# Two decoder blocks on one core: attention heads issued in pairs, the start of the kernel reordered

## The diff under test

Scores of the heads (block 1 softmax, stick-breaking) are issued for two heads at once, the first product of both, then the second of both; so are the value products (also of the forgetting attention). Two banks of PSUM take the pair's scores, the rotary products go to bank 7, and the levels of the linear attention now come ahead of the transposes. In the stick-breaking attention `wt` is no longer written early, and waits are put where a pair needs them. At the start, the second half of x is loaded ahead of the first constants; the first slab is rounded, its remainder made, and multiplied in two halves of its columns; four of six zero products ahead of it go.

```diff
@@ -240,7 +240,7 @@
         for i, n in enumerate(IN1):
             tenant(n, i % 2)
         for n in ("mq0", "mk0", "mq1", "mk1"):
-            tenant(n + "r", 2)
+            tenant(n + "r", 7)
         for L in GLA_LEVELS:
             for par in range(2):
                 tenant(f"lev{L}_{par}", 3 + par)
@@ -249,7 +249,7 @@
         for j in range(2):
             tenant(f"gs{j}", 4 - j)
         for hh in range(MOBA_H):
-            tenant(f"ms{hh}", 5)
+            tenant(f"ms{hh}", 2 if hh % 2 else 5)
             tenant(f"mt{hh}", 6)
             if hh % 2 == 0:
                 tenant(f"mo{hh // 2}", 7)
@@ -410,20 +410,13 @@
                     (dst[:, :, GATE_RANK:].rearrange("p k (a b) -> p k a b", a=4)[:, :, :, 0:2],
                      small[:, :, GATE_RANK:].rearrange("p k (a b) -> p k a b", a=4))]
 
-        def pv_signal(hh):
-
-            name = f"mo{hh // 2}" if hh < 8 else f"fo{(hh - 8) // 2}"
-            return fills(name) if hh % 2 else (s("pv_first"), 1)
-
         def pv_done(hh):
-            name = f"mo{hh // 2}" if hh < 8 else f"fo{(hh - 8) // 2}"
-            return full(name) if hh % 2 else (s("pv_first"), hh // 2 + 1)
-
-        def stick_signal(i):
-            return fills(f"so{i // 2}") if i % 2 else (s("stick_first"), 1)
-
-        def stick_done(i):
-            return full(f"so{i // 2}") if i % 2 else (s("stick_first"), i // 2 + 1)
+
+            return full(f"mo{hh // 2}" if hh < 8 else f"fo{(hh - 8) // 2}")
+
+        def column_half(t, c):
+
+            return t.rearrange("p (k c) -> p k c", k=KT)[:, :, c * P:(c + 1) * P]
 
         def halves(ap):
 
@@ -437,8 +430,7 @@
 
             for tt in range(TT):
                 sp.dma_start(h[:, tt, :], x_in[tt * P:(tt + 1) * P, :]).then_inc(s(f"x{tt}_in"), 16)
-                if tt == 0:
-                    sp.dma_start(cst[:, 0:C_FIRST], cst_in[:, 0:C_FIRST]).then_inc(s("cst_first_in"), 16)
+            sp.dma_start(cst[:, 0:C_FIRST], cst_in[:, 0:C_FIRST]).then_inc(s("cst_first_in"), 16)
             sp.dma_start(vec[:, 0:V_FIRST], vec_in[:, 0:V_FIRST]).then_inc(s("vec_first_in"), 16)
             sp.dma_start(raw[:, 0, :], slabs_in[0]).then_inc(raw_full[0], 16)
             for j in range(1, RAW):
@@ -584,7 +576,10 @@
             for dst, src in small_parts(smh):
                 act.activation(dst, src, ACT.Copy).then_inc(s("small_hi"), 1)
             norm_turned(0)
-            rnd(0)
+            act.wait_ge(raw_full[0], 16)
+            for c in range(2):
+                act.activation(column_half(hiw[:, 0, :], c), column_half(raw[:, 0, :], c), ACT.Copy)\
+                   .then_inc(*((s("half_hi"), 1) if c == 0 else (hi_made, 1)))
             rnd(1)
             rnd(2)
 
@@ -780,15 +775,17 @@
 
                 if i >= 2:
 
-                    act.wait_ge(*stick_done(i - 2))
+                    act.wait_ge(s("stick_soft"), i - 1)
                 act.wait_ge(*given_back(f"ss{i}"))
                 me.step(act, act.activation(ea[i % 2], zs[i % 2], ACT.Abs))
-                me.step(act, act.activation(wt[i % 2], ea[i % 2], ACT.Exp, scale=-1.0))
-                act.activation(ea[i % 2], wt[i % 2], ACT.Ln, bias=1.0).then_inc(s("stick_ln"), 1)
+                me.step(act, act.activation(ea[i % 2], ea[i % 2], ACT.Exp, scale=-1.0))
+                act.activation(ea[i % 2], ea[i % 2], ACT.Ln, bias=1.0).then_inc(s("stick_ln"), 1)
 
             def stick_b(i):
 
                 act.wait_ge(*given_back(f"sr{i}"))
+                if i >= 2:
+                    act.wait_ge(*full("so0"))
                 act.activation(wt[i % 2], zs[i % 2], ACT.Exp).then_inc(s("stick_w"), 1)
 
             def fox_square(j):
@@ -963,7 +960,11 @@
             for (dst, src), (hi, _) in zip(small_parts(sml), small_parts(smh)):
                 dve.tensor_tensor(dst, src, hi.bitcast(F32), ALU.subtract).then_inc(s("small_lo"), 1)
             norm_turned(0)
-            res(0)
+            for c in range(2):
+                dve.wait_ge(*((s("half_hi"), 1) if c == 0 else (hi_made, 1)))
+                dve.tensor_tensor(column_half(low[:, 0, :], c), column_half(raw[:, 0, :], c),
+                                  column_half(hiw[:, 0, :], c).bitcast(F32), ALU.subtract)\
+                   .then_inc(*((s("half_lo"), 1) if c == 0 else (lo_made, 1)))
             dve.memset(onesT, 1.0).then_inc(s("ones_made"), 1)
             res(1)
             res(2)
@@ -1180,6 +1181,8 @@
             def stick_soft(i):
 
                 dve.wait_ge(s("stick_ln"), i + 1)
+                if i >= 2:
+                    dve.wait_ge(*full(f"sr{i - 2}"))
                 dve.scalar_tensor_tensor(out=Lt[i % 2], in0=zs[i % 2], scalar=0.0, in1=ea[i % 2], op0=ALU.max,
                                          op1=ALU.add).then_inc(s("stick_soft"), 1)
 
@@ -1385,6 +1388,15 @@
                                    xlo[:, kt, :], kt == 0, kt == KT - 1)
                 return mm
 
+            def feature_half(o, n, c):
+
+                hi, lo = slab_views(n, KT)
+                cc_ = slice(c * P, (c + 1) * P)
+                for kt in range(KT):
+                    mm = three(o[:, c * T:(c + 1) * T], hi[:, kt, cc_], lo[:, kt, cc_], xhi[:, kt, :], xlo[:, kt, :],
+                               kt == 0, kt == KT - 1)
+                return mm
+
             def token_major(o, n):
 
                 hi, lo = slab_views(n, KT)
@@ -1428,8 +1440,11 @@
             turn(0)
             small_product("gg", slice(0, 128), 0)
             take_bank(pe, "gq")
-            keep_clock("gq", 6)
-            project("in1", "gq", feature_major)
+            keep_clock("gq", 2)
+            pe.wait_ge(s("half_lo"), 1)
+            feature_half(bank("gq"), AT[("in1", "gq")], 0)
+            pe.wait_ge(lo_made, 1)
+            feature_half(bank("gq"), AT[("in1", "gq")], 1).then_inc(*fills("gq"))
 
             take_bank(pe, "z")
             pe.wait_ge(s("vec_first_in"), 16)
@@ -1475,13 +1490,17 @@
                   .then_inc(*fills(name + "r"))
 
             pe.wait_ge(s("cst_rest_in"), 16)
-            def softmax_scores(i, name):
-                take_bank(pe, name)
-                o = bank(name)
-                r, c = slice(64 * (i % 2), 64 * (i % 2) + 64), i // 2
-                pe.wait_ge(s("roped"), 2 if i < 4 else 4)
-                pe.matmul(o[:, 0:P], qT[r, c, 0:P], kT[r, c, 0:P], start=True, stop=True)
-                pe.matmul(o[:, P:3 * P], qT[r, c, P:T], kT[r, c, :], start=True, stop=True).then_inc(*fills(name))
+            def softmax_scores(p):
+
+                pair = [(bank(f"ms{i}"), slice(64 * (i % 2), 64 * (i % 2) + 64)) for i in (2 * p, 2 * p + 1)]
+                for i in (2 * p, 2 * p + 1):
+                    take_bank(pe, f"ms{i}")
+                pe.wait_ge(s("roped"), 2 if p < 2 else 4)
+                for o, r in pair:
+                    pe.matmul(o[:, 0:P], qT[r, p, 0:P], kT[r, p, 0:P], start=True, stop=True)
+                for i, (o, r) in enumerate(pair):
+                    pe.matmul(o[:, P:3 * P], qT[r, p, P:T], kT[r, p, :], start=True, stop=True)\
+                      .then_inc(*fills(f"ms{2 * p + i}"))
 
             def turn_probs(hh, name, pex):
 
@@ -1491,21 +1510,20 @@
                     mm = pe.transpose(bank(name)[:, j * P:(j + 1) * P], pex[hh % 2][:, j * P:(j + 1) * P], ident)
                 mm.then_inc(*fills(name))
 
-            def values(i, hh, turned, name, pt, v0, v1, ready, signal=None):
-
-                if i % 2 == 0:
-                    take_bank(pe, name)
-                pe.wait_ge(*ready)
-                r = slice(64 * (i % 2), 64 * (i % 2) + 64)
-                pe.matmul(bank(name)[r, 0:T], v0, pt[:, 0:T], start=True, stop=False)
-                mm = pe.matmul(bank(name)[r, P:T], v1, pt[:, T:T + P], start=False, stop=True)
-                return mm
-
-            def moba_values(i):
-                cols = slice((i % 4) * HD, (i % 4 + 1) * HD)
-                mm = values(i, i, f"mt{i}", f"mo{i // 2}", pt1[i % 2], mv[:, 0, i // 4, cols], mv[:, 1, i // 4, cols],
-                            given_back(f"mt{i}"))
-                return mm
+            def values(name, heads):
+
+                take_bank(pe, name)
+                for par, (pt, v0, v1) in enumerate(heads):
+                    pe.matmul(bank(name)[64 * par:64 * par + 64, 0:T], v0, pt[:, 0:T], start=True, stop=False)
+                for par, (pt, v0, v1) in enumerate(heads):
+                    mm = pe.matmul(bank(name)[64 * par:64 * par + 64, P:T], v1, pt[:, T:T + P], start=False, stop=True)
+                mm.then_inc(*fills(name))
+
+            def moba_values(p):
+                for i in (2 * p, 2 * p + 1):
+                    pe.wait_ge(*given_back(f"mt{i}"))
+                cols = [slice((i % 4) * HD, (i % 4 + 1) * HD) for i in (2 * p, 2 * p + 1)]
+                values(f"mo{p}", [(pt1[j], mv[:, 0, p // 2, cols[j]], mv[:, 1, p // 2, cols[j]]) for j in range(2)])
 
             def gla_values(hh):
 
```

(70 more changed lines are left out.)

## The computation

```python
# block 1
xn = rms_norm(x, attn_norm_g)
proj = xn @ w_in                                   # mq mk mv | gq gk gv gr gg
y_moba = softmax attention, 8 heads of 64, causal  # mq, mk with rope
y_gla  = gated linear attention, 4 heads
x = x + concat([y_moba, y_gla]) @ w_out
x = x + (silu(conv(rms_norm(x) @ w_ffn_up)[gate]) * ...[val]) @ w_ffn_down
x = rms_norm(x, final_norm_g)
# block 2
proj = rms_norm(x) @ w_in_2                        # conv | gmlp | sq sk sv | fq fk fv | gates
y_c = stick_breaking_attention(sq, sk, sv)         # 4 heads of 64
y_d = forgetting_attention(fq, fk, fv)             # 4 heads of 64
x = x + sum(gates * branches) @ w_out_2
x = x + swiglu(rms_norm(x))
```

## Baseline

| | before |
|---|---|
| time, median of 3 runs | 787.03 us (786.16 to 788.04) |
| time of the profiled execution | 786.88 us |
| its span | 785.1 us |
| PE busy | 766.8 us, 98% of the span |
| DVE busy | 468.8 us, 60% |
| ACT busy | 371.1 us, 47% |
| longest wait of PE in the list of waits (L1491, for VectorE's probabilities, at 92.69 us) | 2.9 us |
| end of the small product `gg`: the first zero product behind it starts | 15.90 us |
| mean DMA rate | 163 GB/s |

### Its profile

The page is one execution under the profiler, slowest core; times in us unless marked ns, Lnnn a source line. Parts: engine busy times, 40 slices in busy tenths (PEclk is TensorE's granted clock), DMA queues, the critical chain, the costliest instruction groups (busy, mean ns, idle before and its releaser), DMA issues.

```text
span 785.1 us, 13438 instructions
## 1 busy us (share of the span) xinstructions
PE 766.8 (98%) x5570; PEld 714.0 (91%) x5570; DVE 468.8 (60%) x532; ACT 371.1 (47%) x440; POOL 56.3 (7%) x63
## 2 busy tenths in 40 slices
PE   7999899999999999999999999999999999999997
PEld 7889687799999999989989999999989999999996
DVE  4569756667676776776537635565774545454542
ACT  6534437455545445555455554545345343434331
POOL 1366400000000000011000000000000000000000
PEclk9999899999999999999999999999999999999999
DMA  7733331534555554444332444445454454555531
GB/s 301 304 121 117 108 109 54 212 111 162 169 206 172 202 193 182 162 160 157 134 140 108 165 158 161 161 167 203 169 168 154 164 207 164 188 186 190 186 108 53
DMA packets 18046, 128.30 MB, mean 163 GB/s; under 512 B 2000, under 2 KB 2256, under 8 KB 2768
## 3 DMA queue, kind: packets, MB, share of 16 engines
q1 hardware_dynamic: 18000, 127.63, 45.1%
HBM read 126.57 MB, written 1.05 MB: 163 GB/s over the span
## 4 chain that ended last, share of the span: by engine, by line
PE 90%; DVE 5%; ACT 2%; issue 1%; DMA 1%; POOL 1%; SPq 0%; DVEq 0%; ACTq 0%
PE ps L1370 28%; PE ps L1371 27%; PE ps L1372 27%; DVE low L903 2%; PE ps L1465 1%; PE ps L1359 1%; PE ps L1500 1%; DMA h<-in_x 1%; DVE h L933 1%; ACT xhi L569 1%; ACT hiw L539 1%; PE ps L1491 1%; PE ps L1474 0%; PE ps L1639 0%; PE ps L1501 0%
## 5 line engine op out<-in xcount | busy, mean ns | idle before, releaser
L903 DVE TENSOR_TENSOR low<-raw,hiw 128x2048 fp32r<-128x2048 f32 x117 | 273.2, 2337 | 184.8 <-ACT hiw L539 184.5
L1370 PE MATMUL ps<-xhi,hiw 128*128 128x256 f32 x1216 | 346.5, 285 | 4.3 <-DVE xlo L950 1.8
L1371 PE MATMUL ps<-xlo,hiw 128*128 128x256 f32 x1216 | 344.1, 283 | 0.0
L1372 PE MATMUL ps<-xhi,low 128*128 128x256 f32 x1216 | 344.0, 283 | 0.0
L539 ACT ACTIVATE hiw<-raw 128x2048 fp32r<-128x2048 f32 x117 | 223.2, 1911 | 90.9 <-PE ps L1372 90.9
L1370 PEld LDWEIGHTS ps<-xhi,hiw 128*128 128x128 f32 x1216 | 232.9, 192 | 8.2 <-issue 2.5
L1371 PEld LDWEIGHTS ps<-xlo,hiw 128*128 128x128 f32 x1216 | 233.0, 192 | 0.7
L1372 PEld LDWEIGHTS ps<-xhi,low 128*128 128x128 f32 x1216 | 233.0, 192 | 0.0
L1370 PE MATMUL ps<-hiw,yhi 128*128 128x512 f32 x208 | 81.5, 392 | 0.0
L1371 PE MATMUL ps<-low,yhi 128*128 128x512 f32 x208 | 81.2, 390 | 0.0
L1372 PE MATMUL ps<-hiw,ylo 128*128 128x512 f32 x208 | 80.9, 389 | 0.0
(11 more groups left out here) (191 smaller groups left out, 744.1 us busy)
## 6 DMA issues: line engine op xcount, KB each, us to landing
raw<-in_slabs SPq DMA_DIRECT2D x117, 1024.0 KB, 4.7
vec<-in_vec SPq DMA_DIRECT2D x1, 1258.5 KB, 8.6
cst<-in_cst SPq DMA_DIRECT2D x1, 1220.0 KB, 14.2
h<-in_x SPq DMA_DIRECT2D x2, 512.0 KB, 4.5
out<-h SPq DMA_DIRECT2D x2, 512.0 KB, 2.6
vec<-in_vec SPq DMA_DIRECT2D x1, 229.0 KB, 5.9
cst<-in_cst SPq DMA_DIRECT2D x1, 66.0 KB, 3.0
```

The costliest lines, as they stand in the source:

```text
L903: dve.tensor_tensor(low[:, n % SPLIT, :], raw[:, n % RAW, :], hiw[:, n % SPLIT, :].bitcast(F32), ALU.subtract).then_inc(lo_made, 1)
L1370: pe.matmul(o, whi, mhi, start=start, stop=False)
L1371: pe.matmul(o, whi, mlo, start=False, stop=False)
L1372: return pe.matmul(o, wlo, mhi, start=False, stop=stop)
```

## Expected

TensorE, busy for 98% of the span, was taken to bound the kernel. 787.0 - 4.8 (score pairs) - 5.4 (value pairs) - 2.4 (start) + 2.0 (waits) = 776.4 us; predicted 776.5 us, range 773.8 to 780.5 us.

## Timing with the edit

| | before | after |
|---|---|---|
| time, median | 786.77 us (785.1 to 788.13, 6 runs) | 782.94 us (782.25 to 784.02, 6 runs) |
| profiled execution / its span | 786.88 / 785.1 us | 782.25 / 780.4 us |
| PE busy | 766.8 us | 753.9 us |
| mean granted clock of TensorE | 0.996 | 0.988 |

What follows compares the result with a forecast made beforehand.

Steps and rivals of the forecast that it cites:

- What bounds the kernel: Whole kernel: TensorE, busy 98% of the span, bounds it; only one 2.9 us wait in block 1 for VectorE's probabilities matters.
- The scores in pairs, six times 0.80 us saved: Attention scores: a pair of heads estimated at 0.90 us, one head alone 0.85 us; six pairs save 4.8 us.
- The value products in pairs, seven times 0.77 us saved: Attention value products: a pair estimated at 0.83 us, one head 0.80 us; seven pairs save 5.4 us, the eighth already paired.
- The start, 2.4 us: Kernel start: TensorE waits until 18.13 us for the whole first remainder; halves and earlier x together counted at 2.4 us.
- The slab in halves: First slab at the start: its first half is ready at about 16.0 us, 2.1 us sooner than 18.13.
- the earlier x: Kernel start: loading x earlier brings up to its 0.5 us of issue, within the 2.4 us counted.
- 2.0 us taken off for waits that grow: Ahead of the 2.9 us wait and at the chain of the gates, part of the saving becomes wait: 2.0 us.
- The way to the other side, 789 us: First attention: VectorE and ScalarE set the pace, 5.6 us lost, pairs wait 2.9 us three times more; chance of slower 0.03.

## Afterwards

### Why the prediction was wrong

The forecast was 776.5 us, with a range of 773.8 to 780.5 us; measured were 782.94 us, 3.8 us faster than before instead of some 10.5 us. The main cause: the change issues head 7's attention scores ahead of the first output projection and lets them occupy PSUM bank 2, which is one of its four accumulator banks, and ScalarE reads those scores late. TensorE stands still for 10.4 us, from the last transposes to 127.17 us, and then runs at half clock for 6 us, which costs 2.8 us more. With head 7's scores alone put back into bank 5 and behind the first output slab, the kernel took 771.93 us instead of 782.94 us. With the conflict put into the kernel before (head 7's scores ahead of the first output slab and in bank 2, nothing else), that one took 10.7 us more (797.62 against 786.96 us).

The Trainium skill, "TensorEngine Tiling (Array Packing)", section "Gotcha 1: PSUM Pressure", says that row tiles which run at the same time write to different PSUM banks. The code of this change agrees, a pair's scores lie in banks 5 and 2; no run here tried them in one bank.

Point by point:

- **What bounds the kernel.** TensorE was said to bound it, with one wait of 2.9 us to mind. That held for the kernel before and was then taken to hold for the one after. This is the step that failed: the sum counted only waits that the old profile shows and put 2.0 us on their growth, and the wait for bank 2 stood in it at nothing; it measured 10.4 us, with 2.8 us of half clock behind it. The change moved tiles between banks, and the wait that this makes is in no row of the old profile. Two entries of the kernel's table of banks had to be read together: odd heads' scores in bank 2, and the output's accumulators `w1_0` to `w1_3` in banks 0 to 3. The price was then in the order of two engines: on ScalarE head 7's exponentials stand behind the gates, two table loads of 1.28 us and a slab's rounding of 1.90 us and end at 126.97 us, and on VectorE its maximum stands behind the gates too and ends at 126.02 us.
- **The scores in pairs, six times 0.80 us saved.** Right, and a little small. A pair takes 0.86 us ahead of transposes and 0.76 us ahead of a level of the linear attention, against 0.85 us for one head before, and the level behind it is 0.1 us shorter: 0.84 to 1.04 us saved for each pair.
- **The value products in pairs, seven times 0.77 us saved.** Right: a pair takes 0.81 us against 0.80 us for one head. In block 2, where no wait is in the way, two pairs of scores and four of values were forecast at 4.7 us, and the lead over the kernel before grew by 6.0 us from the first stick-breaking scores to the spatial gate; no run shows where the other 1.3 us come from.
- **The start, 2.4 us.** Right in its mechanism and small in size: the first slab starts 2.9 us earlier in the trace, without a wait, and the new start put alone into the kernel before made it 4.0 us faster (782.92 against 786.96 us). The slab in halves was counted at 2.1 us and the earlier x at the 0.3 us left. In the changed kernel the small product ahead of the first slab starts 1.0 us earlier (11.82 against 12.82 us), which is the earlier x, and the halves bring the other 1.9 us. With the start alone the first slab is 2.6 us earlier, and the other 1.4 us come at the wait of 2.9 us, behind which more of the work runs at full clock. The pairs came on top of the start, and the wait for the bank took away all that they brought.
- **2.0 us taken off for waits that grow.** Wrong in sign. TensorE's wait for the probabilities shrank from 2.9 to 2.4 us, that for the gates of the linear attention stayed at 1.5 us. The change also issues a level of the linear attention ahead of the transposes that wait here; before, that level stood behind the wait and took 2.08 us at half clock, now it takes 1.16 us ahead of the wait, in time that TensorE had partly spent waiting. That this is worth some 2 us is read from the two timelines; no run tried the order alone.
- **The way to the other side, 789 us.** It was put down to VectorE and ScalarE as too slow for a denser TensorE, and to pairs that wait 2.9 us each for their second head. (The gain in the first attention that it gives up is 4 x 0.80 + 3 x 0.77 = 5.5 us by the forecast's own prices, not 5.6.) They aren't too slow: moving head 7's maximum and exponentials directly behind those of head 6, with no work taken away and all pairs kept, cut the wait from 10.4 to 3.2 us and the time to 773.96 us. And the longest wait of a pair of values in the changed kernel is 0.6 us. What counted was where head 7's softmax stood in the orders of VectorE and ScalarE.

With the bank out of the way the rest of the sum was too careful: 771.93 us measured with one pair of scores given up, 776.5 us forecast.

### What to carry to other kernels

A change that moves a tile to another buffer or bank is to be costed twice, for the work it makes faster and for the next user of that bank: who must read the tile last, and where that read stands in its engine's order. A profile of the kernel before can't show such a wait; the table of which tile uses which bank, read with the order of each engine, can. And a wait on TensorE is dearer than its length: what stands behind it may run at half clock, here 2.8 us on top of 10.4 us.

### What the runs showed of the hardware

Two float32 products of 64 rows, or of 64 output columns, in different halves of the array cost together what one costs alone: 0.86 against 0.85 us for scores, 0.81 against 0.80 us for values. The forecast had 0.90 us for the scores and 0.83 us for the values. The Trainium skill, "TensorE: Matmul & The Clock Gate", section "Part 3: Packing small matmuls — row/col tiling", says that such tiles run at the same time; these rows agree.

The granted clock fell not only behind the 10.4 us wait but behind much shorter ones. With head 7's softmax moved ahead, it was 0.50 for about 3 us behind the wait of 3.2 us; in the changed kernel it was 0.50 from 89 to 91 us, behind the wait of 2.4 us; and in the kernel before, behind the 2.9 us wait, the windows of PE's timeline show 0.53 and 0.50:

```profile
92.00:96.00 4.00, 3.31 (x17) 2.29 (x19) 1.67 (x6) 1.68 (x6) 0.19 (x1) 0.53 0.75 262
96.00:98.00 2.00, 2.00 (x15) 1.77 (x14) 0.93 (x2) 0.00 (x0) 0.00 (x0) 0.50 0.00 0
```

So a price read there would have been nearly double: the level behind that wait shows 2.08 us, the same kind of level at full clock, one slab later, 1.16 us.
